# A two-layer transformer kernel on one core: state matmuls moved into a border, and the first tile's high part formed by VectorE

**Profiler page.** The page is one execution under the profiler, slowest core; times in us unless marked ns, Lnnn a source line. Parts: engine busy times, 40 slices in busy tenths (PEclk is TensorE's granted clock), DMA queues, the critical chain, the costliest instruction groups (busy, mean ns, idle before and its releaser), DMA issues.

```text
span 1322.6 us, 24605 instructions
## 1 busy us (share of the span) xinstructions
PE 1309.7 (99%) x9500; PEld 1283.8 (97%) x9500; DVE 813.0 (61%) x1263; ACT 634.0 (48%) x1015; POOL 131.7 (10%) x176
## 2 busy tenths in 40 slices
PE   9999999999999999999999999999999999999998
PEld 8999999999999999999999999999999999999998
DVE  7755543687776856553495655438876777556432
ACT  6544433654556644443464443437435575444333
POOL 1000000450011100000030000005400130000000
PEclk9999999999999999999999999999999999999999
DMA  8555564563344554545545455555533355554552
GB/s 229 163 174 162 152 184 135 137 159 94 89 120 128 147 155 143 155 136 151 162 119 153 144 155 153 151 141 148 135 87 96 89 155 164 148 153 141 145 150 65
DMA packets 352027, 187.41 MB, mean 142 GB/s; under 512 B 9016, under 2 KB 348788, under 8 KB 351960
## 3 DMA queue, kind: packets, MB, share of 16 engines
q1 hardware_dynamic: 348376, 177.78, 47.9%
q0 software_dynamic: 2800, 7.85, 1.9%
q10 hardware_dynamic: 784, 0.86, 0.2%
HBM read 180.82 MB, written 4.33 MB: 140 GB/s over the span
## 4 chain that ended last, share of the span: by engine, by line
PE 92%; DVE 3%; ACT 2%; POOL 1%; issue 1%; DMA 1%; DVEq 1%; ACTq 0%; SPq 0%; POOLq 0%
PE ps L716 27%; PE ps L717 26%; PE ps L718 26%; PE ps L736 1%; PE ps L740 1%; PE ps L743 1%; POOL x L576 1%; DVE w_l L568 1%; PE ps L1005 1%; PE ps L1093 1%; PE ps L1069 1%; PE ps L930 1%; PE ps L981 0%; PE ps L900 0%; PE ps L903 0%
## 5 line engine op out<-in xcount | busy, mean ns | idle before, releaser
L716 PE MATMUL ps<-xn_l,w_h 128*128 128x320 f32 x1696 | 532.3, 314 | 0.0
L718 PE MATMUL ps<-xn_h,w_h 128*128 128x320 f32 x1696 | 523.4, 309 | 0.0
L717 PE MATMUL ps<-xn_h,w_l 128*128 128x320 f32 x1696 | 523.4, 309 | 0.0
L568 DVE TENSOR_TENSOR w_l<-raw,w_h 128x1024 fp32r<-128x1024 f32 (+1 forms) x336 | 401.0, 1197 | 159.0 <-ACT w_h L556 158.7
L556 ACT ACTIVATE w_h<-raw 128x1024 fp32r<-128x1024 f32 (+1 forms) x336 | 346.5, 1034 | 212.9 <-DMA raw<-in_ffn_w_down_dram 128.6
L716 PEld LDWEIGHTS ps<-xn_l,w_h 128*128 128x128 f32 x1696 | 318.7, 188 | 3.8 <-issue 1.0
L717 PEld LDWEIGHTS ps<-xn_h,w_l 128*128 128x128 f32 x1696 | 318.8, 188 | 0.9
L718 PEld LDWEIGHTS ps<-xn_h,w_h 128*128 128x128 f32 x1696 | 318.6, 188 | 0.0
L716 PE MATMUL ps<-hid_l,w_h 128*128 128x320 f32 x704 | 217.3, 309 | 0.0
L717 PE MATMUL ps<-hid_h,w_l 128*128 128x320 f32 x704 | 217.2, 309 | 0.0
L718 PE MATMUL ps<-hid_h,w_h 128*128 128x320 f32 x704 | 217.2, 309 | 0.0
(11 more groups left out here) (309 smaller groups left out, 1261.9 us busy)
## 6 DMA issues: line engine op xcount, KB each, us to landing
raw<-in_ffn_w_up_dram SPq DMA_DIRECT2D x172, 512.0 KB, 3.8
raw<-in_ffn_w_down_dram SPq DMA_DIRECT2D x64, 448.0 KB, 3.7
raw<-in_w_in_dram SPq DMA_DIRECT2D x52, 512.0 KB, 3.8
raw<-in_ffn_w_down_dram SPq DMA_DIRECT2D x32, 512.0 KB, 4.0
raw<-in_w_out_dram SPq DMA_DIRECT2D x16, 512.0 KB, 4.2
const<-in_tables_dram POOLq DMA_DIRECT2D x8, 288.0 KB, 4.4
raw<-in_ffn_w_up_dram SPq DMA_DIRECT2D x8, 256.0 KB, 6.5
y<-z SPq DMA_DIRECT2D x16, 80.0 KB, 2.5
```

The costliest lines, as they stand in the source:

```text
L568: dve.tensor_tensor(w_l[s][:, 0:cols], raw[s][:, 0:cols], w_h[s][:, 0:cols], ALU.subtract).then_inc(w_lo, 1)
L716: pe.matmul(out, w_h[s][:, w], xl, start=first, stop=False)
L717: pe.matmul(out, w_l[s][:, w], xh, start=False, stop=False)
L718: return pe.matmul(out, w_h[s][:, w], xh, start=False, stop=last)
```

**Old kernel.**

- median of 3 runs: 1324.12 us (1323.88 to 1324.34)
- the profiled execution's own time: 1324.38 us
- its span: 1322.6 us, 24605 instructions
- PE (TensorE) busy: 1309.7 us, 99%
- PE weight load busy: 1283.8 us, 97%
- DVE (VectorE) busy: 813.0 us, 61%
- ACT (ScalarE) busy: 634.0 us, 48%
- POOL (GpSimd) busy: 131.7 us, 10%
- granted TensorE clock: 0.999
- share of the chain that ended last: PE 92%, DVE 3%, ACT 2%, POOL 1%

**Computes.**

```python
def _layer(x, l, P, past_k, past_v, s_gla0, s_ret0):
    h = _rms_norm(x, P['ffn1_norm_pre'][l])
    x = x + 0.5 * _rms_norm(_swiglu(h, P['ffn1_w_up'][l], P['ffn1_w_down'][l]), P['ffn1_norm_post'][l])
    h = _rms_norm(x, P['mix_norm_pre'][l])
    m, k_rows, v_rows, s_gla, s_ret = _mixer(h, l, P, past_k, past_v, s_gla0, s_ret0)
    x = x + _rms_norm(m, P['mix_norm_post'][l])
    h = _rms_norm(x, P['ffn2_norm_pre'][l])
    x = x + 0.5 * _rms_norm(_swiglu(h, P['ffn2_w_up'][l], P['ffn2_w_down'][l]), P['ffn2_norm_post'][l])
    return x, k_rows, v_rows, s_gla, s_ret
...
# in _mixer: gated linear attention, differential attention and retention, side by side.
# The two recurrent ones also return their new state; per chunk of tokens
        s_new = jnp.exp(b_last)[..., None] * s + jnp.einsum(
            'bhsd,bhsv->bhdv', kc * jnp.exp(b_last[:, :, None, :] - b), vc)      # GLA
        s_new = c_dec[None, :, None, None] * s + jnp.einsum(
            'bhsd,bhsv->bhdv', kc * k_dec[None, :, :, None], vc)                 # retention
```

**Change tried.** The matmuls of both recurrent states leave the mixer's schedule. They are done in the border from MIX to F2, beside and after `spread`; ACT copies the two banks to SBUF during the opening, and DVE forms the states from there during F2. `ret_state` writes bank 5 rather than the shared bank 3. At all borders but the kernel's first opening, VectorE forms the high part of tile 0 from old x and y in two operations and its low part in two more; x itself is updated for tile 0 after all other tiles, and its square is the last to enter the sum. `keep_busy` gets one matmul fewer. The opening interleaves the first two weight tiles of the second half. Two head splits of ACT and one transpose step (`tok` 7) stand later in the mixer. At the end of the kernel the rows of y are turned row block by row block, not tile by tile.

```diff
-       ("gla_state",), ("ret_kt", 0), ("part", 14, 0, 2), ("gla_o", 0), ...
+       ("ret_kt", 0), ("part", 14, 0, 2), ("gla_o", 0), ...
-    + [("ret_state",), ("att_t", 0), ("att_s", 2), ("att_a", 1)] + P8[17][:1] + ...
+    + [("att_t", 0), ("att_s", 2), ("att_a", 1)] + P8[17][:1] + ...
...
+            def gla_state_begin(l):
+                pe.wait_ge(evac, l * GROUPS + G_OUT + 5)
+                after(pe, l, "act", "ketok")
+                pe.matmul(ps[:, 4, 0:256], gk_tok[:, 0, :], gv_tok[:, 0, :], start=True, stop=False)
+
+            def states(l):
+                pe.matmul(ps[:, 4, 0:256], gk_tok[:, 1, :], gv_tok[:, 1, :], start=False, stop=True)
+                mark("pe", pe.matmul(ps[:, 4, 256:512], gk_tok[:, 2, :], gv_tok[:, 2, :], ...), "gla_state")
+                pe.wait_ge(evac, l * GROUPS + G_OUT + 6)
+                after(pe, l, "act", "ret_kt1")
+                after(pe, l, "act", "tok11")
+                for j in range(2):
+                    c = slice(j * P, (j + 1) * P)
+                    for i in range(2):
+                        pe.matmul(ps[:, 5, 2 * j * P:(2 * j + 1) * P], rk_tok[:, i, c], rv_tok[:, i, c], ...)
+                    mm = pe.matmul(ps[:, 5, (2 * j + 1) * P:(2 * j + 2) * P], rk_tok[:, 2, c], rv_tok[:, 2, c], ...)
+                mark("pe", mm, "ret_state")
...
             def spread(l, m):
-                pe.matmul(ps_rs[:, 0:256], C("ident"), const[:, 0:256], start=True, stop=True)
+                if m == 1:
+                    gla_state_begin(l)
+                else:
+                    pe.matmul(ps_rs[:, 0:256], C("ident"), const[:, 0:256], start=True, stop=True)
...
                 spread(l, 1)
-                keep_busy(4)
+                states(l)
                 ffn(l, U_F2, G_F2, 4, 3, 2)
...
             def post(l, n, norm, copied=None):                       # DVE
-                add_first(0)
+                gain = gains[l][:, norm, 0:1]
+                dve.scalar_tensor_tensor(sq[0][:, :], y[:, 0, :], gain, ps_rs[:, 0:T], ALU.mult, ALU.mult)
                 dve.drain()
-                dve.tensor_tensor(x[:, 0, :], x[:, 0, :], y[:, 0, :], ALU.add).then_inc(x_new, 1)
+                dve.scalar_tensor_tensor(xn_h[:, 0, :], x[:, 0, :], gain, sq[0][:, :], ALU.mult, ALU.add).then_inc(xn_hi, 1)
                 add_first(1)
+                dve.drain()
+                dve.scalar_tensor_tensor(sq[1][:, :], x[:, 0, :], gain, xn_h[:, 0, :], ALU.mult, ALU.subtract)
+                dve.drain()
+                dve.tensor_tensor(xn_l[:, 0, :], sq[1][:, :], sq[0][:, :], ALU.add).then_inc(xn_lo, 1)
                 add_first(2)
-                for k in range(KD):
+                add_first(3)
+                for k in range(1, KD):
...
+                add_first(0)
+                dve.drain()
+                dve.tensor_tensor(x[:, 0, :], x[:, 0, :], y[:, 0, :], ALU.add).then_inc(x_new, 1)
...
             def sum_x(l, m):                                         # DVE
...
-                dve.tensor_tensor(ssum[:, :], ssum[:, :], ssum_x[:, :], ALU.add).then_inc(x_sum, 1)
+                dve.tensor_tensor(ssum[:, :], ssum[:, :], ssum_x[:, :], ALU.add)
+                dve.drain()
+                dve.wait_ge(sq_x, (l * 3 + m) * KD + KD)
+                dve.tensor_tensor(ssum[:, :], ssum[:, :], y[:, 0, :], ALU.add).then_inc(x_sum, 1)
...
             def pre(l, n, norm, m, u0):                              # ACT, all but the first opening
+                    for k in range(1, KD):
+                        act.wait_ge(x_new, (l * 3 + m) * KD + k)
+                        split_hi(l, n, k, x, norm)
+                        if k > 1:
+                            square(k - 1)
+                    square(KD - 1)
+                    act.wait_ge(x_new, (l * 3 + m) * KD + KD)
+                    square(0)
                 for v in (5,) if l == 0 and n == 0 else (4, 5):
                     hi(act, l, u0 + v)
                 if n == 1:
                     past_keys(l)
+                if n == 3:
+                    state_copies(l)
                 act.preload_act_table(ACT.Sqrt)
                 root_x(l, m)
...
                     if norm == 0:
                         turn_past_keys(l)
-                        keep_busy(2)
+                        keep_busy(1)
                     else:
-                        keep_busy(4)
+                        keep_busy(3)
...
+            def turned_rows(hf):
+                for i in (2, 0, 1):
+                    for k in range(4 * hf, 4 * hf + 4):
+                        mm = pe.transpose(ps[:, Y_BANK[2 * i + hf], ...], y[:, k, TOK[i]:TOK[i] + P], C("ident"))
+                    mm.then_inc(y_turn, 1)
```

More of the change, by code:

```diff
@@ L58 @@
 HEAD_ORDER = (2, 3, 0, 1, 4, 6, 5, 7)
+LATE_HI = (2, 3)
 SPREAD_BANK = (3, 5, 4, 5, 4, 5, 4, 5)
@@ L89 @@
        ("part", 12, 3, 8), ("level", 7), ("ketok",), ("part", 13, 0, 5), ("level", 8), ("ret_dec",), ("part", 13, 5, 8),
-       ("gla_state",), ("ret_kt", 0), ("part", 14, 0, 2), ("gla_o", 0), ("gla_o", 1), ("ret_kt", 1), ("part", 14, 2, 5), ("ret_s", 0),
+       ("ret_kt", 0), ("part", 14, 0, 2), ("gla_o", 0), ("gla_o", 1), ("ret_kt", 1), ("part", 14, 2, 5), ("ret_s", 0),
        ("part", 14, 5, 8)]
@@ L183, in milestones @@
             dve.append(f"head{n}")
+    pe += ["gla_state", "ret_state"]
+    act.append("state_copies")
+    dve.append("states")
     return {"pe": pe, "act": act, "dve": dve, "pool": pool}
@@ L317, in build @@
         up = [place(f"up{s}", [P, T]) for s in range(3)]
+        ffn_end = here[0]
         assert here[0] <= nc.sbuf_usable_end
@@ L341, in build @@
         probs_t = place("probs_t", [P, 3, P])
+        kc_at = here[0]
         kc_t = place("kc_t", [P, H, PAST])
+        st_raw = nc.alloc_sbuf_tensor_at("st_raw", [P, 2, 512], F32, offset=kc_at)
+        assert ffn_end <= kc_at and 2 * 512 <= H * PAST
         vc = place("vc", [P, 2, H * P])
@@ L589, in sum_x @@
                 for k in range(5, KD):
[L590 removed]
+                    pool.wait_ge(sq_x, (l * 3 + n) * KD + k)
                     if k > 5:
@@ L668, in _ @@
                             dist(l, n + 2)
[L669 to L674, removed]
                     elif kind == "tok" and n == 7:
@@ L688, in _ @@
                              f"inv_{n}")
[L689 to L694, removed]
                 add_y(l, 1)
                 sum_x(l, 2)
+                after(pool, l, "dve", "states")
+                then_pass(pool)
+                for i, name in enumerate(("prompt", "sample")):
+                    pool.dma_start(outs[f"state_gla_{name}"][bass.ds(l, 1), 0].rearrange("a h d v -> (a h d) v"),
+                                   st_a[:, i, :]).then_inc(st_stored, 16)
+                    pool.dma_start(outs[f"state_ret_{name}"][bass.ds(l, 1), 0].rearrange("a (j h) d v -> (a h d) j v", j=2),
+                                   st_r[:, i, :, :]).then_inc(st_stored, 16)
                 if l < DEPTH - 1:
@@ L747, in opening, with first_two @@
             def opening(l, u0, n, m):
+                pe.wait_ge(evac, l * GROUPS + {U_F1: G_F1, U_MIX: G_MIX, U_F2: G_F2}[u0])
                 for i in range(KD // 2):
                     opening_step(l, u0, n, i)
-                if u0 == U_MIX:
-                    low_rank_and_next(l, n)
-                for t in range(2 if u0 == U_MIX else 0, OPENING):
+                first_two(l, u0, n)
+                for t in range(2, OPENING):
                     if t == OPENING - 1:
                         stat_x(l, m)
[L756 to L761, removed]
+                    tile_part(slot(l, u0 + t), t, KD // 2, KD)
+            def first_two(l, u0, n):
                 rest = range(KD // 2, KD)
-                block = lambda w, t, k: w[slot(l, U_MIX + t)][:, k * P:(k + 1) * P]
+                block = lambda w, t, k: w[slot(l, u0 + t)][:, k * P:(k + 1) * P]
                 for k in rest:
                     pe.wait_ge(xn_hi, (l * 4 + n) * KD + k + 1)
[L767 to L770, removed]
+                    for t in range(2):
+                        pe.matmul(ps[:, t, 0:T], block(w_h, t, k), xn_h[:, k, :], start=False, stop=False)
+                        if u0 + t != U_MIX:
+                            pe.matmul(ps[:, t, 0:T], block(w_l, t, k), xn_h[:, k, :], start=False, stop=False)
                 for t in range(2):
@@ L793, in stat_y @@
                 mm.then_inc(ss_mm, 1)
+            def gla_state_begin(l):
[4 more added lines that the diff above has]
+                pe.matmul(ps[:, 4, 0:256], gk_tok[:, 1, :], gv_tok[:, 1, :], start=False, stop=True)
+                mark("pe", pe.matmul(ps[:, 4, 256:512], gk_tok[:, 2, :], gv_tok[:, 2, :], start=True, stop=True,
+                                     skip_group_check=True), "gla_state")
+                pe.wait_ge(evac, l * GROUPS + G_OUT + 6)
[4 more added lines that the diff above has]
+                    for i in range(2):
```

(82 more changed lines are left out.)

34 lines of the change are left out of this document (13 added, 21 removed).

**After the run.** About level: a run takes 0.37% more time than it did.

The changed kernel takes 1329.01 us (median of 7 runs, 1328.60 to 1329.45), the kernel before 1324.12 us on the same chip (7 runs, 1323.58 to 1324.81). The ratio is 1.0037, with a 95% interval of 1.0027 to 1.0046: slower by 4.9 us. The span of the profiled execution grew from 1322.6 to 1327.0 us at the same granted clock, 0.999.

What follows compares the result with a forecast made beforehand. TensorE, busy 99% of the span, was taken to bound the kernel unless another engine takes over in the mixer. Terms -5.4 + 1.0 + 0.5 - 0.3 + 1.4 - 0.7 = -3.5 us gave 1320.6 us, range 1316.8 to 1323.2.

Steps and rivals of the forecast that it cites:

- x of tile 0 and its square come last: At the borders: two more VectorE operations, 1.1 us, of which 0.4 us was expected to show before the sum of squares.
- term of +1.4 us: Two borders into the mixer: late sum of squares and ScalarE's later weight copies cost perhaps 0.7 us each.
- 0.7 us in each of the two borders into the mixer: Expected cost there, since TensorE takes up the sum just when ready and ScalarE's weight copies come later.
- rival for a slower kernel: Mixer's VectorE and ScalarE chain sets its length, late sum stalls every border over 1 us: near 1328 us; slower 0.06.
- The opening can start 0.6 us earlier in three borders: Borders other than mixer to second feed-forward: low part and tile 1 come no earlier, so about 0.3 us stays.
- term of +0.5 us: Border from mixer to second feed-forward: moved matmuls replace constants but start the opening 0.25 us later, twice.
- The mixer loses 5.4 us of matmuls: State matmuls leave TensorE's queue in the mixer: 2.7 us a layer, 5.4 us in all.
- 1 us comes back as waits: In the mixer, attention steps now standing closer together were expected to return about 1 us as waits.
- Turning y by row blocks saves 0.7 us at the end: End of the kernel: the last additions were to start about 0.7 us earlier.
- near 1317: Kernel time in us that the prediction gave if the losses in the borders don't show.

**Why the prediction was wrong.**

The prediction was 1320.6 us and faster; measured were 1329.01 us and slower, 4.9 us over the kernel before.

**The main cause.** At each of the five borders between stages GpSimd adds y to x for seven tiles, about 1.05 us each, and paces the opening, TensorE's first four weight tiles of the next stage. The sum of squares of the new x, which TensorE needs ahead of the last of these weight tiles, is finished by VectorE after the additions. The change puts tile 0's low part, two operations, on VectorE ahead of the scaling of y of tile 2, for which GpSimd waits. GpSimd then pauses 1.39 us in every border, and two more operations of VectorE (x of tile 0, 1.1 us) stand between its loop over the tiles and the sum. The sum is ready 16.74 us after the inverse root that starts the border instead of 14.88, and TensorE waits for it in all five borders, 4.2 us in all; the stretch up to the matmul that takes it up grew by 6.6 us. With the borders as before and all else changed the kernel took 1320.08 us. With the low part and one idle operation (0.48 us) put ahead of y of tile 2 in the old border, so that GpSimd paused 1.23 us, it took 1324.03 us; with two idle operations after the loop as well, 1327.24 us. Scaling y of tile 2 first in the changed kernel only moved the pause to tile 3 (0.83 us) and took 1.7 us off. The profiled spans of the kernel of 1327.24 us and the changed one still differ by 2.1 us, of which 0.7 us, in the second mixer, has no cause found.

**The borders: x of tile 0 and its square come last, two operations of 1.1 us, of which 0.4 us was to show in the sum.** This is the step that failed, in the prediction's term of +1.4 us. The end of the loop was seen, its head was not: the prediction has no term for GpSimd, though the diff puts two operations ahead of y of tile 2. These took 1.20 and 0.49 us, the first beside GpSimd's first addition. The sum came 1.86 us later, not 0.4.

**The same term: 0.7 us in each of the two borders into the mixer.** From inverse root to the matmul that takes up the sum, the borders into the mixer lost 1.6 to 1.7 us each, and the borders into a feed-forward, where that matmul had been due 0.8 us after the sum was ready, still lost 1.1 us each. The price was given to the wrong number of borders: five, not two. The prediction had named a late sum that stalls every border by over 1 us in its rival for a slower kernel, near 1328 us, to which it gave 0.06. That half of the rival came true; the other half, that nothing is won in the mixer, did not.

**The opening can start 0.6 us earlier in three borders, and 0.3 us of it stays.** It did start earlier, in the border into the mixer by 0.49 us, and TensorE then waited 0.91 us for tile 0's low part. Nothing of it was left when the sum was due.

**In the border to the second feed-forward the moved matmuls start the opening 0.25 us later.** It began 3.13 us after the inverse root, before 3.10: they fit into time that was filled with constants. So the term of +0.5 us was nothing.

**The mixer loses 5.4 us of matmuls, 1 us comes back as waits.** This term was mis-sized too. With the borders as before, the mixers (from the matmul that takes up the sum to the next inverse root) took 1.1 and 1.0 us less, 2.1 in all and not 4.4. The matmuls of the gated-linear-attention state, 1.35 us a layer, had stood where VectorE made the operand of the next transposes; with them gone TensorE waited 0.99 us there in each layer. Those of the retention state, 1.37 us, left no wait in their place. Late in the mixer more came back: TensorE waited up to 0.6 us for VectorE's probabilities, 1.2 us over both layers, and 0.6 us for the low part of a weight tile, where no such waits were listed before, while 0.8 us of waits for the transposed probabilities and 1.1 us for ScalarE's `qz` went. These waits leave about 1.4 us of the difference without a cause.

**Turning y by row blocks saves 0.7 us at the end.** The stretch from the last inverse root to the end of the span fell by 0.86 us (8.33 to 7.47).

The terms that are left with the borders as before add up to -4.6 us (-5.4 + 1.0 + 0.5 - 0.7), and that kernel was 4.1 us faster. The nearness is chance: the mixer gave 2.1 us only, the 0.5 did not come, and the openings took 1.0 us less over five borders up to the matmul that takes up the sum (77.4 to 76.4 us), which had no term. What shortened them no run tests alone. Nor does "near 1317" for borders without losses follow from the prediction's own sum: without the 1.4 us it gives 1319.2, and without the 0.5 as well 1318.7.

**What to carry to other kernels.**

An operation moved to another engine takes its place in that engine's queue; follow whose operand now stands behind it, for a third engine may be the one that paces the stage. Work that is "last and out of the way" is on the path if the stage ends in a sum over all tiles: compare when the sum is ready with when it is asked for, in every place where it occurs (here it was ready 0.25 us ahead in two borders and 0.8 us in three, and came 1.86 us later). And matmuls taken out of a stage give their time back only where the next one's operand is already there.

**What the runs showed of the hardware.**

An operation of VectorE on 320 columns with two operands in SBUF took longer when it ran into an addition of GpSimd. The three-operand form took 0.55 us where it formed tile 0's high part and GpSimd was idle, and 1.20 us as the first operation of the low part: it started within 0.01 us of an addition of GpSimd of 0.87 us and ended 0.34 us after it. In the changed kernel's trace all such operations that started during an addition of GpSimd, two operands or three, ended 0.34 to 0.36 us after it and lasted 0.59 to 1.21 us. Cut to one column, the update of x still took 0.59 us and ended 0.02 us after the addition. The scaling of y, which has one operand in PSUM and one in SBUF, took 0.47 to 0.49 us at any time, GpSimd at work or not. When VectorE was first by 0.17 us (three idle operations put into the old border), its operation took 0.55 us, and GpSimd's seven additions took 7.66 us instead of 7.39.

The Trainium skill has the rule in "SBUF — State Buffer", section "Who interferes with whom": VectorE with two SBUF inputs and a GpSimd instruction that reads SBUF meet at one read interface, and whichever starts first holds it. This trace agrees in that the operations which started second ended after GpSimd's, by 0.34 to 0.36 us. So the first operation of the low part was the dearest of the four for tile 0's high and low part, at twice the price of any other.
